# The ramp, the index block and the late blocks of a sparse-attention layer put in a new order, and two weight units split for three products

## What was changed

The ramp: the first 256 columns of the third K unit (its columns regrouped on the host, so that they serve `k_second(0, 2)` and `k_second(1, 2)`) are loaded ahead of the second x slice, x slices 1 and 2 are taken in halves, with the products of the rounded half first, and two `k_second` steps stand in the ramp. The index block: the index keys go to PSUM banks 2 and 7, the whole third column block of K comes before most of the fourth, index logits are interleaved with it, the row norm is applied to the index weights instead of the index queries, and some small operations move between engines. All V units are rounded by ScalarE, five of the roundings now as tasks in the search. The late blocks: new places in the ring, a new order of ScalarE's and VectorE's lists, the convolution's result made in parts of one and three blocks, and the last two zc units rounded by ScalarE, split by VectorE and multiplied in three products. The core of the diff:

```diff
-K_UNITS = (0, 1, 2, 6)
+K_UNITS = (0, 1, 2, 3)
...
-Q_UNITS = (3, 4, 5, 7)
-V_UNITS = tuple(range(8, 12))
+Q_UNITS = (4, 5, 6, 8)
...
-PLAIN_UNITS = (OWN_UNITS[ZC_BLOCK][2], OWN_UNITS[ZC_BLOCK][3])
-WHOLE_UNITS = CONV_UNITS + PLAIN_UNITS
+WHOLE_UNITS = CONV_UNITS
...
-CONV_PLACES = (1, 2, 4, 0)
-TAIL_PLACES = (6, 3, 1, 2, 4, 0, 5)
+CONV_PLACES = (4, 2, 0, 1)
+TAIL_PLACES = (6, 3, 4, 2, 0, 1, 5)
...
+EARLY = slice(0, 2 * P)
...
-W5.0 W5.1 S3 O3 W5.2 T4 W5.3 T5 Y O4 F0 F1 T6 O5 F2 T7 F3 O6 F4 O7 F5 G0 G1 G2""")
-ACT_STEPS = steps("""h21 h22 h23 h24 e0 e1 h25 t0 e2 ta e3 t1 g0 g1 o0 h28 t2 o1 e4 g2 h29 tc e5 t3 g3 o2 h30 h31 h32 h33 o3 e6 g4 g5
-t4 e7 h34 t5 h35 o4 g6 h36 t6 h37 o5 g7 h38 t7 h39 o6 o7""")
-DVE_STEPS = steps("""u m0 m1 m2 p0 m3 r0 r1 ga p1 o0 r2 m4 p2 r3 o1 m5 gz p3 r4 o2 r5 m6 o3 m7 p4 gb r6 yq p5 o4 p6 r7 o5 p7 o6 o7""")
...
+W5.0 W5.1 T4 S3 O3 W5.2 W5.3 T5 Y O4 F0 F1 T6 O5 F2 T7 F3 O6 F4 O7 F5 G0 G1 G2""")
+ACT_STEPS = steps("""h21 h22 h23 h24 e0 e1 h25 t0 e2 h26 ta e3 t1 h27 g0 g1 o0 h28 h29 h30 t2 o1 e4 g2 h31 tc e5 t3 g3 o2 h32 t4 h33 h34 o3 e6 g4 g5
+e7 t5 h35 o4 h36 g6 t6 h37 o5 g7 h38 t7 h39 o6 o7""")
+DVE_STEPS = steps("""u m0 m1 m2 p0 m3 r0 r1 ga w26 p1 o0 w27 r2 m4 p2 r3 o1 y1 m5 gz p3 r4 o2 r5 p4 m6 m7 o3 y3 gb yq p5 r6 o4 p6 r7 o5 y5 p7 o6 o7 y7""")
+DVE_UNITS = (OWN_UNITS[ZC_BLOCK][2], OWN_UNITS[ZC_BLOCK][3])
...
-TASKS = {3: ["P"], 7: ["R4", "R5"], 8: ["R6", "R7"], 10: ["B"], 17: ["Q", "V0"], 18: ["V1"], 19: ["V2"], 21: ["V3"],
-         24: ["V4"], 27: ["V5"], 28: ["H20"], 30: ["V6"], 31: ["V7"]}
+TASKS = {2: ["H7"], 3: ["H8"], 4: ["R4", "R5"], 5: ["H9"], 6: ["H10"], 7: ["R6", "R7"], 9: ["P", "H11"], 12: ["B"], 18: ["Q", "V0"], 19: ["V1"], 20: ["V2"], 22: ["V3"],
+         25: ["V4"], 28: ["V5"], 29: ["H20"], 31: ["V6", "V7"]}
...
+KI_BANK = (2, 7)
...
+                if k == 1:
+                    for n in range(2):
+                        cols = slice(n * HALF, (n + 1) * HALF)
+                        sp.dma_start(xraw[:, k, cols], t_in["xT"][k][:, cols]).then_inc(x1_loaded[n], 16)
+                    return
...
+                sp.dma_start(first_b[:, X_B], t_in["first_b"][:, X_B]).then_inc(first_loaded[1], 16)
+                sp.dma_start(unit_raw(K_UNITS[2])[:, EARLY], t_in["units"][K_UNITS[2]][:, EARLY]).then_inc(early_loaded, 16)
+                sp.dma_start(first_b[:, X_B.stop:], t_in["first_b"][:, X_B.stop:]).then_inc(first_loaded[2], 16)
                 load_x(1)
...
+                sp.dma_start(unit_raw(2)[:, EARLY.stop:], t_in["units"][2][:, EARLY.stop:]).then_inc(unit_loaded[2], 16)
...
+                for n in (7, 8, 9, 10):
+                    load_unit(n)
...
+            pool.wait_ge(S["early_hi"], 1)
...
-            pool.wait_ge(S["ki_rope"], 3)
...
-            for n in (10, 11):
-                pool.wait_ge(*unit_arrived(n))
-                g.tensor_scalar(unit_hi(n), unit_raw(n), 1.0, None, ALU.mult).then_inc(S["v_w_hi"], 1)
...
+            split_unit(3)
...
+            pool.wait_ge(S["ki_hi"], 2)
+            g.tensor_tensor(kiH[HD:P, HALF:SEQ], kk[0:HD, HALF:SEQ], kiH[0:HD, HALF:SEQ].bitcast(F32), ALU.subtract).then_inc(S["ki_rest"], 1)
...
+            for n in range(4, 12):
...
+            def k_second(k, cb, halves=(0, 1)):
+                unit = K_UNITS[2 + k // 4]
+                if cb == 2 and k in (0, 2):
+                    pe.wait_ge(S["k2_lo"] if k else S["early_lo"], 1)
...
+            k_second(0, 2)
...
                 for n in range(2):
-                    pe.wait_ge(S["x_lo"], 2 * k + n + 1 if k < 2 else k + 3)
...
+                    at = [k_columns(0, cb, k) for cb in range(2)]
+                    pe.wait_ge(S["x_hi"], 2 * k + n + 1)
+                    mm(ki_bank(n), wi2[:, k, :], xh[:, k, cols], start=False, stop=False)
+                    for cb in range(2):
+                        mm(k_bank(cb, n), unit_hi(0)[:, at[cb]], xh[:, k, cols], start=False, stop=False)
+                    for cb in range(2):
+                        mm(k_bank(cb, n), unit_lo(0)[:, at[cb]], xh[:, k, cols], start=False, stop=False)
+                    pe.wait_ge(S["x_lo"], 2 * k + n + 1)
+                    mm(ki_bank(n), wi2[:, k, :], xl[:, k, cols], start=False, stop=False)
+                    for cb in range(2):
+                        mm(k_bank(cb, n), unit_hi(0)[:, at[cb]], xl[:, k, cols], start=False, stop=False)
+                if k == 1:
+                    k_second(1, 2)
...
-            def plain_unit(b, j, bank):
-                n = OWN_UNITS[b][j]
-                pe.wait_ge(*unit_arrived(n))
-                for kk_ in range(2):
-                    k = 2 * j + kk_
-                    i = mm(pb[bank], xg[:, k, HALO:OWN], unit_raw(n)[:, kk_ * HALF:(kk_ + 1) * HALF], start=(k == 0), stop=(k == KB - 1))
-                i.then_inc(S["own_unit"] if j < 3 else S["own_psum"], 1)
...
-            for k in range(3):
-                k_second(k, 2)
-            norm_rows()
-            k_second(3, 2)
...
+            k_second(2, 2)
+            k_second(3, 2, (0,))
...
             for h in range(IH):
...
             i.then_inc(S["qiT_psum"], 1)
...
+            k_second(3, 2, (1,))
+            k_second(4, 2)
+            k_second(5, 2, (0,))
+            norm_rows(0)
+            k_second(5, 2, (1,))
+            norm_rows(1)
+            k_second(6, 2, (0,))
...
+            logits(0)
...
+            for j in (1, 2):
+                pe.wait_ge(S["k_raw"], j)
+                logits(j)
+            logits(3)
+            k_second(7, 2, (1,))
+            logits(4)
...
+            logits(7)
+            for k in (1, 2, 3):
+                k_second(k, 3)
+            pe.wait_ge(S["rbc_ready"], 2)
             for j in range(3):
-                if j:
-                    pe.wait_ge(S["k_raw"], j + 2)
-                logits(j)
-            k_second(2, 3)
...
-            own_unit(Q_BLOCK, 2, 7)
+                own_unit(Q_BLOCK, j, 7)
...
-                        (plain_unit if OWN_UNITS[a][j] in PLAIN_UNITS else own_unit)(a, j, 7)
+                        own_unit(a, j, 7)
...
-                    pe.wait_ge(S["yc_lo"] if a < 4 else S["ya_lo"], a // 2 + 1 if a < 4 else a - 3)
+                    pe.wait_ge(S["yc_lo"] if a < 4 else S["ya_lo"], min(a, 1) + 1 if a < 4 else a - 3)
...
+            act.wait_ge(early_loaded, 16)
+            A(unit_hi(2)[:, EARLY], unit_raw(2)[:, EARLY], ACT.Copy).then_inc(S["early_hi"], 1)
...
+            act.wait_ge(x_loaded[2], 16)
+            for n in range(2):
+                round_x(2, xraw[:, 2, half[n]], half[n])
...
+            round_iq(0)
...
+            round_iq(1)
+            round_unit(2)
+            round_unit(3)
...
+            act.wait_ge(S["iq_psum"], 1)
+            A(iq[:, 0:IH * HD], pb[2][:, 0:IH * HD], ACT.Copy)
+            A(w_raw[:], pb[2][:, IH * HD:IQC], ACT.Copy).then_inc(S["iq_ready"], 1)
...
-            for n in (7, 8, 9):
+            relu(0)
+            round_unit(4)
+            for j in range(1, len(LOGITS)):
+                relu(j)
+            for n in (5, 6):
...
+            scale_k(2)
+            scale_k(3)
...
-            scale_h()
...
             V.scalar_tensor_tensor(mE[:], mC[:], need[:], over[:], ALU.subtract, ALU.is_gt).then_inc(st, 1)
+            scale_h()
...
+                if kind == "w":
+                    dve.wait_ge(*unit_is_hi(a))
+                    V.tensor_tensor(unit_lo(a), unit_raw(a), unit_hi(a).bitcast(F32), ALU.subtract).then_inc(S["zc_lo"], 1)
...
-                    if a % 2:
...
+                if kind == "y":
...
-                    part = [slice(2 * h, 2 * h + 2) for h in range(2)]
...
+                    part = [slice(0, 1), slice(1, CB)]
...
                     y_high(0)
                     y_whole(0)
+                    y_low(0)
                     y_high(1)
-                    y_low(0)
                     y_whole(1)
                     y_low(1)
```

More of the change, by code:

```diff
@@ L72 @@
 CONV_UNITS = OWN_UNITS[H_BLOCK] + OWN_UNITS[C_BLOCK]
-PLAIN_UNITS = (OWN_UNITS[ZC_BLOCK][2], OWN_UNITS[ZC_BLOCK][3])
-WHOLE_UNITS = CONV_UNITS + PLAIN_UNITS
+WHOLE_UNITS = CONV_UNITS
 RING = 5
-PLACES = (0, 1, 2, 3, 4, 0, 1, 3, 2, 4, 0, 3)
+PLACES = (0, 1, 2, 3, 4, 0, 1, 2, 4, 0, 1, 3)
 FIRST_TAIL = CONV_UNITS[-1] + 1
-CONV_PLACES = (1, 2, 4, 0)
-TAIL_PLACES = (6, 3, 1, 2, 4, 0, 5)
+CONV_PLACES = (4, 2, 0, 1)
+TAIL_PLACES = (6, 3, 4, 2, 0, 1, 5)
 FIRST = 2 * P
+HALVES = 3
+EARLY = slice(0, 2 * P)
+SECOND_PARTS = (slice(2 * P, HALF), slice(HALF, 2 * HALF))
 def parts(*widths):
@@ L287, in build @@
         row_loaded = [sem(f"row_loaded{t}") for t in range(TILES)]
-        first_loaded = [sem(f"first_loaded{n}") for n in range(2)]
+        first_loaded = [sem(f"first_loaded{n}") for n in range(3)]
         x_loaded = [sem(f"x_loaded{k}") for k in range(KB)]
+        x1_loaded = [sem(f"x1_loaded{n}") for n in range(2)]
         ki_w_loaded = sem("ki_w_loaded")
+        early_loaded = sem("early_loaded")
```

(139 more changed lines are left out.)

149 lines of the change are left out of this document (61 added, 88 removed).

## What the kernel has to compute

```python
xn = rms_norm(x, norm_pre_g)                       # x (1, 1024, 1024) float32
proj = jnp.einsum("bsd,dp->bsp", xn, w_in)
(h, b_gate, c_gate, z_conv, q, k, v, z_attn, q_idx, k_idx, w_idx) = split(proj)   # 8 x 512, then 256, 64, 4

u = c_gate * h                                     # group A
y_conv = b_gate * causal_depthwise_conv3(u, conv_w) * silu(z_conv)

q, k, q_idx, k_idx = rope_partial(...)             # first 16 of 64 dims; 8 heads, 4 index heads
logits = einsum("bqhd,bsd->bqhs", q_idx, k_idx) * 64 ** -0.5          # group B
score = einsum("bqh,bqhs->bqs", w_idx * 4 ** -0.5, relu(logits))
score = where(admissible, score, -inf)             # chunks of 64 rows
sel = top_k(score, 256)
o = softmax(q . k[sel] * 64 ** -0.5) @ v[sel]
y_attn = o * silu(z_attn)

y = concat([y_conv, y_attn]) @ w_out
x = x + rms_norm(y, norm_post_g)
```

## Baseline

| | |
|---|---|
| time, median of 3 runs | 193.7 us (193.45 to 193.87) |
| profiled execution, span of the slowest core | 191.7 us (the cores: 189.5 to 191.7) |
| TensorE (PE) busy | 180.7 us, 94% |
| its weight loads (PEld) | 150.5 us |
| VectorE (DVE), ScalarE (ACT), GpSimd (POOL) busy | 132.7, 122.3, 116.7 us |
| chain of waits that ended last | PE 83%, DMA 6%, POOL, DVE, ACT 2% each |
| granted TensorE clock | 0.995 and 0.996 (medians of the dies) |

### Profiler output for the unedited kernel

How to read it: one execution, slowest core, us unless ns; L and a number is a source line. 1 busy time by engine, 2 the same in 40 slices (tenths; PEclk the granted TensorE clock), 3 DMA queues, 4 the chain that set the end, 5 groups by cost and what they waited for, 6 DMA issues and landing times.

```text
span 191.7 us, 2851 instructions; the slowest of 8 cores (189.5 to 191.7 us)
## 1 busy us (share of the span) xinstructions
PE 180.7 (94%) x968; PEld 150.5 (79%) x968; DVE 132.7 (69%) x334; ACT 122.3 (64%) x218; POOL 116.7 (61%) x67
## 2 busy tenths in 40 slices
PE   6986999999999999999999999999999999889980
PEld 6854888898777888888888888999688677679970
DVE  0526921748986676998689999998485866886353
ACT  4449585984893736445464668784767689877560
POOL 1022200506559798984904999942999848999910
PEclk9999999999999999999999999999999999999999
DMA  7899999969736946947246269953857567387002
GB/s 179 204 289 345 335 328 291 359 188 250 233 67 222 286 121 189 269 68 162 84 71 172 92 190 307 281 209 113 254 210 245 173 202 228 118 195 245 1 0 109
DMA packets 13438, 37.78 MB, mean 197 GB/s; under 512 B 2144, under 2 KB 4320, under 8 KB 13424
## 3 DMA queue, kind: packets, MB, share of 16 engines
q1 hardware_dynamic: 13280, 37.34, 65.1%
q10 hardware_dynamic: 144, 0.26, 0.4%
HBM read 34.39 MB, written 0.52 MB: 182 GB/s over the span
## 4 chain that ended last, share of the span: by engine, by line
PE 83%; DMA 6%; POOL 2%; DVE 2%; ACT 2%; issue 1%; SPq 1%; DVEq 0%; ACTq 0%
PE banks L593 19%; PE banks L594 19%; PE banks L595 19%; PE banks L687 7%; DMA xraw<-xT 6%; PE banks L865 4%; PE banks L850 4%; PE banks L839 3%; POOL wlo L515 2%; PE banks L676 2%; PE banks L634 2%; PE banks L635 1%; PE banks L723 1%; PE banks L724 1%; DVE xl L1089 1%
## 5 line engine op out<-in xcount | busy, mean ns | idle before, releaser
L515 POOL TENSOR_TENSOR wlo<-wraw,whi 128x1024 fp32r<-128x1024 f32 x25 | 59.5, 2401 | 21.8 <-ACT whi L908 13.4
L593 PE MATMUL banks<-whi,xh 128*128 128x512 f32 x72 | 28.2, 392 | 0.0
L595 PE MATMUL banks<-whi,xl 128*128 128x512 f32 x72 | 28.0, 390 | 0.0
L594 PE MATMUL banks<-wlo,xh 128*128 128x512 f32 x72 | 28.0, 389 | 0.0
L908 ACT ACTIVATE whi<-wraw 128x1024 fp32r<-128x1024 f32 x23 | 23.7, 1053 | 6.5 <-DMA wraw<-units 6.3
L593 PE MATMUL banks<-xh,whi 128*128 128x512 f32 x60 | 23.7, 394 | 0.1
L594 PE MATMUL banks<-xl,whi 128*128 128x512 f32 x60 | 23.4, 390 | 0.0
L595 PE MATMUL banks<-xh,wlo 128*128 128x512 f32 x60 | 23.4, 390 | 0.0
L1006 ACT ACTIVATE junk_low<-key,cand 128x512 bf16<-128x512 f32 x16 | 11.6, 723 | 11.1 <-DVE cand L1250 7.8
L1006 ACT ACTIVATE junk_high<-key,cand 128x512 bf16<-128x512 int16 x16 | 11.5, 722 | 10.3 <-DVE cand L1250 10.3
L595 PEld LDWEIGHTS banks<-whi,xl 128*128 128x128 f32 x72 | 13.5, 188 | 2.9
(11 more groups left out here) (225 smaller groups left out, 444.7 us busy)
## 6 DMA issues: line engine op xcount, KB each, us to landing
wraw<-units SPq DMA_DIRECT2D x30, 512.0 KB, 4.8
rows<-x_rows SPq DMA_DIRECT2D x8, 512.0 KB, 16.9
xraw<-xT SPq DMA_DIRECT2D x7, 512.0 KB, 12.9
more_raw<-units SPq DMA_DIRECT2D x5, 512.0 KB, 4.6
whi_raw<-units SPq DMA_DIRECT2D x4, 512.0 KB, 6.0
iqraw<-w_iq SPq DMA_DIRECT2D x2, 520.0 KB, 21.5
adm<-admit SPq DMA_DIRECT2D x2, 512.0 KB, 5.8
xg<-own_T SPq DMA_DIRECT2D x1, 520.0 KB, 6.1
```

Source lines behind the costliest of these rows:

```text
L515: g.tensor_tensor(unit_lo(n), unit_raw(n), unit_hi(n).bitcast(F32), ALU.subtract).then_inc(S["w_lo"], 1)
L593: mm(acc, lh, rh, start=first, stop=False)
L594: mm(acc, lh, rl_, start=False, stop=False)
L595: return mm(acc, ll, rh, start=False, stop=last)
```

## Forecast, written ahead of the run

TensorE was taken to bound the kernel (chain of waits 83% PE). Ramp -2.1, zc units -0.6, late gaps -0.6 and new waits +0.6 made -2.7 us, with a further -0.8 likely: 190.2 us, between 188.2 and 192.6.

## On the chip

Run time went down by 0.5%.

In 17 runs the changed kernel took 193.0 us (median), the kernel before 193.8 us beside it. The ratio is 0.995, with a 95% interval of 0.9933 to 0.9967: 1.0 us faster, where 3.5 us was forecast, and outside the range of 188.2 to 192.6 us. The medians are over all runs, some of which took 210 us and more with cores of one die at a lower granted clock; the ratios and the medians of cores leave such runs out.

A forecast was written before the change was run, and what follows sets the result against it.

The forecast's parts named there:

- That TensorE bounds the kernel, and that the search would keep ahead of it: Whole kernel: waits 83% PE, next product ready almost everywhere; if PE reaches the scores 2 us sooner, the search should end sooner too.
- another reason, roundings moved into the search: Key search: it should end sooner, as three roundings ahead of its first step go into its steps, where ScalarE has slack.
- The strongest other side: Key search: five weight roundings wait for loads, stretch it some 3 us, scores wait for the mask: 195.0 us; chance of slower 0.10.
- The ramp, -2.1 us: Start of the kernel: 2.8 us of later products fill gaps of 0.89 and 1.58 us, second x slice perhaps 0.4 later: -2.1 us.
- New waits in the index block, +0.6 us: Index block: index queries asked for only some 2 us after their product, passing through four engines; new waits cost +0.6 us.
- The two zc units, -0.6 us: Last two zc units: three products instead of plain ones, 2.8 us on PE instead of 3.44: -0.6 us.
- The late gaps, -0.6 us and a share of 0.8: Late blocks: smaller first convolution part takes some gaps, -0.6 us; further -0.8 likely from gap before Q block and tighter late order.

## Review

### Why the prediction was wrong: right way, a third of the size

The main cause: two losses of about 1 us each took most of the forecast gain of 3.5 us. One is the end of the key search. It came about 3 us sooner, but there it ran into GpSimd's last K splits, so that the mask hardly came sooner; on one to three of the eight cores TensorE stood before the scores, and the slowest core sets the time. With the last search steps cut short the ratio to the kernel before went from 0.995 to 0.9894, with GpSimd relieved of two K roundings to 0.9912. The other is the index block, where TensorE waits for a chain through ScalarE and VectorE on every core; with the transposes of the index queries a step later and ScalarE's list put in the order of that chain the ratio was 0.9907, and together with the relieved GpSimd 0.9848 (0.9819 to 0.9877), 190.85 us. Of this second loss 0.6 us had been counted; the ramp brought at least half a microsecond less than its 2.1 us. That 190.85 lies within 0.7 us of the forecast 190.2 is no success of the forecast: it takes two edits that were not in it.

Point by point:

- **That TensorE bounds the kernel, and that the search would keep ahead of it.** This step failed. The prediction saw the mask complete about when the scores began, concluded that an earlier search gives an earlier mask, and put the work after the search at no extra cost. The search of core 1 ended 3.4 us sooner, the mask 0.8 us. The tail after the search, the operations on the whole row, went from 7.6 to 10.2 us, because GpSimd was still splitting K and the first za unit: a two-input operation of 1.27 us took 2.95, one of 1.23 took 2.77, and where GpSimd had started first the scan of 2.29 us took 4.34. With GpSimd done earlier all of these were back at 1.28, 1.22 and 2.29 us on all eight cores, and the tail at 6.95 us. Such a scan was seen on eight cores of 32, in the profiled executions of the changed kernel and of three variants that keep the whole search and GpSimd's splits (the transposes of the index queries later; those and ScalarE's list in order; the zc units whole again). In each of the four the slowest core was one of them; in the changed kernel it took 190.1 us beside a median of 188.4. What the scores waited for there is the scaled h of the convolution, which the change had put one operation later in the tail than before. Such a core loses more than that wait (1.0 us): GpSimd's next splits wait for the mask, and TensorE later for those (0.5 us).
- **Which core is late.** On six of those 32 cores the scores waited 0.4 us or more, and these are the six on which the operation that puts the key together, in the middle of the search, took 2.2 to 3.2 us instead of 1.23; the slowest core of each execution is among them. On the slowest core of the changed kernel it overlapped GpSimd's rotation of K, and its search ended 2.1 us after that of core 1 (123.5 against 121.4 us). In the kernel before seven cores of eight had this delay, so of the 3 us by which the search ends sooner 1.9 us are its going away on most cores. The prediction gave another reason, roundings moved into the search; for the 1.9 us it was right by luck.
- **The strongest other side, that five weight roundings in the search wait for loads and stretch it by 3 us.** It named the right place, the mask, but not the cause: there were such waits (0.5 and 1.4 us on one core), and the search still ended 3 us sooner.
- **The ramp, -2.1 us.** Mechanism right, size off: -1.5 us on the median core (12 products, 2.7 us, done in a stretch 1.2 us longer), and in six further executions with the same ramp the stretch was 1.2 to 1.9 us longer, so 0.8 to 1.5 us. The gaps of 0.89 and 1.58 us were read from one core, the slowest of that execution; the eight cores had 2.5, 1.4, 0.8, 0.8, 0, 0.6, 0 and 0.9 us there. On the core that was read, 2.7 us was won.
- **New waits in the index block, +0.6 us.** Foreseen, and undersized: the gap costs about 1.45 us on every core, of which 1.0 us stays at the transposes of Q. It was not the one wait: put off by a K step, it came back 1.2 us long (both from start to start) at the row norm.
- **The two zc units, -0.6 us.** The arithmetic on TensorE holds (3.44 us against 12 products of 0.23), but with the units whole again the late stretch took 35.5 us against 35.3, and the ratio was 0.9966 (0.9943 to 0.9989) against 0.995: a few tenths at most. Where TensorE waits instead was not traced.
- **The late gaps, -0.6 us and a share of 0.8.** About right. From the first scores to the output projection the median core needs 35.3 us instead of 36.9, and with the zc units put back nearly the same, so about 1.4 us comes from the new order: a wait of 0.7 us for a remainder and the 0.6 us before the first output product, both on every core before, are gone.

The sum by stage on the median core, -1.5 + 1.0 - 1.6, is -2.1 us; its span fell by 2.4 us in the profiled execution (medians of stages need not add up). In 14 runs the median core was at 188.95 us, about 1.7 us below the 190.7 of the kernel before in its runs beside the experiments. The slowest core fell by 1.0 us, from 191.5 to 190.5 us (medians of the same runs), and that is the time.

VectorE and GpSimd hold each other up for whole operations here: the scan started at 125.75 us under a GpSimd split that ended at 127.94, and was done 2.15 us later, at 130.09, a little under its own 2.29 us. The Trainium skill, "SBUF — State Buffer", section "SBUF: two separate sides", says that the two share a port pair which is an exclusive lock, taken for the whole instruction by whichever starts first; a VectorE operation with two SBUF inputs takes part in this against a GpSimd operation that reads SBUF. The trace agrees: both inputs of the scan and of the split lie in SBUF, and the scan took about its own time from the split's end.

What stays open is why the operation in the middle of the search meets GpSimd's rotation on one core and not on another, and what the earlier place of the scaled h alone would give; neither was tried.

### What to carry to other kernels

Ask of a serial side chain not only when it will end but what it will then run beside: an operation that gets ahead of its neighbour can lose in collisions what it won. The trace before can show it: here one core whose search ended early had the long tail already, so compare the durations of one operation over all cores. Read a gap on all cores before pricing it, and look at the spread of the cores after a change, since the slowest one is the time. When a wait for a chain through several engines is to go, put each engine's list in the order of the chain; moving one consumer only moves the wait.

### What was not expected of the hardware

A collision of VectorE with GpSimd shows in no wait: it lies inside the duration of the operation (2.29 us becomes 4.34 for the same scan, 2.36 becomes 4.06 for the same GpSimd split), so what found it was a comparison of durations, core by core. And who is held up depends on who starts first: the scan where the split had begun 0.6 us ahead of it, the split where the scan had begun 0.4 us ahead.
